# First attention: the reciprocal row sums as a diagonal matrix in the product that turns the probabilities

## What was changed

After the exponential, VectorE multiplies the 128x128 identity by the reciprocal row sums, which gives a diagonal matrix in one of four new buffers, in place of multiplying the probabilities. TensorE multiplies each 128-column piece of the raw exponentials with that diagonal, in place of a transpose against the identity. VectorE also waits until the product that last read the diagonal's buffer is done.

```diff
+        DI1 = [at(f"diag1_{i}", 96 + 0.5 * i, [P, P]) for i in range(4)]
...
                         for k in range(len(kts)):
-                            last = nc.tensor.transpose(b[:, k * P:(k + 1) * P], P1[slot_][:, k * P:(k + 1) * P], ident)
+                            last = mm(b[:, k * P:(k + 1) * P], P1[slot_][:, k * P:(k + 1) * P], DI1[slot_][:, :],
+                                      start=True, stop=True)
                         last.then_inc(filled, 1)
...
             def probabilities(j):
-                n, p = item1(j // 2)[4], P1[j % 4]
                 dve.wait_ge(a_exp, j + 1)
                 nc.vector.reciprocal(RR[j % 4], RS[j % 4]).then_inc(a_rr, 1)
                 dve.wait_ge(a_rr, j + 1)
-                ts(p[:, 0:n], p[:, 0:n], RR[j % 4], None, ALU.mult).then_inc(a_nrm, 1)
+                if j >= 4:
+                    dve.wait_ge(filled, fill_no(("a1t", j // 2 - 2, j % 2)))
+                ts(DI1[j % 4][:, :], ident, RR[j % 4], None, ALU.mult).then_inc(a_nrm, 1)
```

## The program it belongs to

```python
s = jnp.einsum('bhcd,bhicjd->bhcij', q_r, k_nb).astype(jnp.float32)
...
s = s + bias[None].astype(jnp.float32)
pr = jax.nn.softmax(s.reshape(B, H, GRID_W, kh * WIN_COLS), axis=-1)
...
return jnp.einsum('bhcij,bhicjd->bhcd', pr, v_nb)
```

## Baseline

| what | value |
|---|---|
| median of three runs | 2179.74 us |
| the profiled execution's own time | 2181.42 us |
| its span in the trace | 2179.6 us |
| TensorE matmuls busy, whole span | 1993.5 us (91%) |
| VectorE busy, whole span | 917.6 us (42%) |
| first attention, 122 to 212 us: TensorE / VectorE / ScalarE busy | 66.79 / 65.67 / 35.67 us of 90 |
| granted TensorE clock in 130 to 170 us | 0.50 |
| granted TensorE clock in 170 to 176, 176 to 182, 182 to 190, 190 to 200 us | 0.70, 0.72, 0.83, 0.84 |

### Its profile

How to read it: one execution, slowest core, us unless ns; L and a number is a source line. 1 busy time by engine, 2 the same in 40 slices (tenths; PEclk the granted TensorE clock), 3 DMA queues, 4 the chain that set the end, 5 groups by cost and what they waited for, 6 DMA issues and landing times.

```text
span 2179.6 us, 24073 instructions
## 1 busy us (share of the span) xinstructions
PE 1993.5 (91%) x9125; PEld 1175.5 (54%) x9125; DVE 917.6 (42%) x1483; ACT 567.4 (26%) x980; POOL 38.8 (2%) x40
## 2 busy tenths in 40 slices
PE   7977989999999999999999789999999998989798
PEld 6744733322222222222222377888888686867687
DVE  4876441111111111111111256475464768686963
ACT  4334321110011101001110244433232544453510
POOL 1050000000000000000000000000000000000000
PEclk9967999999999999999999998999999998989899
DMA  8441469999999999999999934454243222011010
GB/s 267 141 140 39 164 252 422 422 422 422 422 422 422 422 422 422 422 422 422 422 422 422 374 97 146 166 172 160 79 162 113 76 79 76 20 59 58 21 39 39
DMA packets 132040, 528.14 MB, mean 242 GB/s; under 512 B 9862, under 2 KB 55748, under 8 KB 82692
## 3 DMA queue, kind: packets, MB, share of 16 engines
q1 hardware_dynamic: 129348, 520.55, 60.6%
q0 software_dynamic: 1008, 3.52, 0.7%
q10 hardware_dynamic: 1616, 3.15, 0.4%
HBM read 524.95 MB, written 2.23 MB: 242 GB/s over the span
## 4 chain that ended last, share of the span: by engine, by line
PE 52%; DMA 33%; DVE 9%; issue 2%; ACT 2%; SPq 1%; DVEq 0%; ACTq 0%
DMA w_expert<-in_w_gate 16%; DMA w_expert<-in_w_up 15%; PE bank L794 7%; PE bank L795 7%; PE bank L796 7%; PE bank L983 6%; PE bank L814 5%; PE bank L816 5%; PE bank L815 5%; PE bank L826 1%; PE bank L993 1%; DMA raw<-in_w_ple_gate 1%; PE bank L1175 1%; DVE s L1675 1%; SPq L643 1%
## 5 line engine op out<-in xcount | busy, mean ns | idle before, releaser
L983 PE MATMUL bank<-w_expert,chosen 128*64 128x512 f32 x2048 | 483.7, 602 | 62.2 <-DMA w_expert<-in_w_up 46.0
L983 PEld LDWEIGHTS bank<-w_expert,chosen 128*64 128x64 f32 x2048 | 130.4, 136 | 395.6 <-issue 232.7
L1752 DVE TENSOR_TENSOR x_res<-x_res,bank 128x512 f32<-128x512 f32 x136 | 87.3, 683 | 428.5 <-PE bank L1002 408.2
L794 PE MATMUL bank<-act_hi,w_hi 128*128 128x512 f32 x608 | 248.6, 409 | 0.1
L1512 DVE TENSOR_TENSOR w_lo<-raw,w_hi 128x2048 fp32r<-128x2048 f32 x75 | 171.8, 2291 | 171.1 <-ACT w_hi L1200 171.1
L796 PE MATMUL bank<-act_hi,w_lo 128*128 128x512 f32 x608 | 237.8, 391 | 0.0
L795 PE MATMUL bank<-act_lo,w_hi 128*128 128x512 f32 x608 | 237.7, 391 | 0.0
L993 PE MATMUL bank<-w_expert,hidden_t 128*64 128x512 f32 x1024 | 229.9, 596 | 5.9 <-ACT hidden_t L1371 4.6
L1200 ACT CAST w_hi<-raw 128x2048 fp32r<-128x2048 f32 x75 | 142.9, 1905 | 172.3 <-PE bank L816 166.7
L1774 DVE TENSOR_TENSOR hidden_rows<-gate_silu,bank 128x512 f32<-128x512 f32 x32 | 20.6, 684 | 364.3 <-PE bank L983 364.3
L1574 DVE RECIPROCAL full<-full 128x512 f32<-128x512 f32 x38 | 127.3, 3349 | 64.0 <-ACT full L1254 64.0
(11 more groups left out here) (255 smaller groups left out, 2346.4 us busy)
## 6 DMA issues: line engine op xcount, KB each, us to landing
w_expert<-in_w_gate SPq DMA_DIRECT2D x128, 1024.0 KB, 24.9
w_expert<-in_w_up SPq DMA_DIRECT2D x128, 1024.0 KB, 26.5
w_expert<-in_w_down SPq DMA_DIRECT2D x128, 1024.0 KB, 26.2
raw<-in_a_w_in SPq DMA_DIRECT2D x24, 1024.0 KB, 5.4
raw<-in_b_w_in SPq DMA_DIRECT2D x16, 1024.0 KB, 5.3
raw<-in_a_ada_w SPq DMA_DIRECT2D x12, 1024.0 KB, 5.0
raw<-in_b_ada_w SPq DMA_DIRECT2D x12, 1024.0 KB, 6.1
raw<-in_kv_ada_w SPq DMA_DIRECT2D x8, 1024.0 KB, 5.4
```

The costliest lines, as they stand in the source:

```text
L794: mm(b[:, :], hi[:, cols], ah[:, kc, :], start=(kc == 0), stop=False)
L983: last = mm(PS[b0 + n][HALF[x], :], XE[:, k % 4, HALF[k // 4]], WE[place][:, r], start=(k == 0), stop=(k == KD - 1), skip_group_check=True)
L1752: tt(part, part, ps[:, :], ALU.add).then_inc(d_add, 1)
```

## A guess before measuring

The prediction took the first attention stage to be bound by a chain through several engines, no single one the limit; 6 us added on TensorE less 3.5 us saved on VectorE gave +2.5 us, so 2182.2 us, range 2176.5 to 2188.

## Measured

The edit hardly moved the run time (-0.22%).

The changed kernel takes 2175.59 us in the median of 20 runs (2173.09 to 2180.04), against 2180.35 us (2177.71 to 2184.68) for the kernel before in 20 runs. The ratio is 0.9978, 95% interval 0.9972 to 0.9985: 0.22% or 4.8 us faster (3.3 to 6.1). The profiled execution took 2175.45 us, with a span of 2173.6 us.

The account below looks back on a forecast made before the run.

Parts of the forecast that it names:

- 80 additional records on TensorE: First attention stage: products take two records where transposes take one; 10.4 us at full clock, 6 us on the path.
- 3.5 us saved on VectorE: First attention stage: 128-column diagonals replace wider scalings, saving 4.7 us of VectorE time, 3.5 us counted on the path.
- 0.15 us for each of 32 scalings: First attention stage: scaling of 256 or 384 columns at 0.43 us becomes a diagonal at 0.28 us.
- the first head's additional records were hidden: First attention steps: half of the additional records, the first head's, mostly hide under VectorE's work on the second head.
- the sign of the forecast: Whole kernel: a loss of 2.5 us; chance of slower by over 0.2% 0.30, within 0.2% 0.60.
- The way to a gain: First attention: denser TensorE work brings the full clock earlier, ending near 2174 us; faster by over 0.2% had chance 0.10.
- The strongest way to a loss: First attention at half clock: first head's products last 1.6 us, outlast VectorE's step, about 14 us on path, 2190 us.
- a ring of small instructions: First attention, sixteen two-head steps: scores, bias and row minimum, exponential, scaling, turning, next scores; no single engine the limit.

Follow-up runs that it names:

- one part alone: Kernel before, with a plain float32 product against the identity in place of each transpose, scaling as before: 2182.91 us, ratio 1.0013.
- the other alone: Changed kernel with transposes against the identity in place of the products, 128-column diagonal written but not used: 2177.79 us, ratio 0.9989.

## Afterwards

### Why the prediction was wrong

The prediction was 2182.2 us, a small loss of 2.5 us, with a range of 2176.5 to 2188; the kernel took 2175.59 us, 4.8 us less than before. The loss was a sum of two terms, 6 us for 80 additional records on TensorE less 3.5 us saved on VectorE. The step that failed is the first: the records were priced at the clock of the trace before, and the clock rose. Below, the stage (the first attention) is taken in three parts: the first six steps, beside which GpSimd works; the nine steps behind them, the quiet part; and the tail with the last step.

**Main cause.** VectorE's shorter scaling made the kernel faster. Kernels with the 128-column write took 2174.3 to 2177.8 us, whether TensorE then used one transpose, two transposes, the product, or a mix (those with transposes leave out the division by the row sums); kernels with the wide scaling took 2179.7 to 2180.4 us as before, 2181.4 us with every transpose issued twice, and 2182.9 us with the product. So at the same 160 records in TensorE the narrow write is worth 2182.9 - 2175.9 = 7.0 us with products and 2181.4 - 2176.5 = 4.8 us with doubled transposes, and with single transposes 2179.8 - 2177.8 = 2.0 us. In the profiled executions the stage took 92.5 us before and 94.1 and 95.0 us in the other two kernels with the wide scaling, and 86.4 to 88.3 us in all five executions with the narrow one. The gain isn't VectorE's own time alone: the narrow write came with a higher granted clock even where nothing else changed (0.73 over the stage against 0.63, with single transposes).

**The saving on VectorE was near in size, and had two effects beside it that stood in no term.** The prediction took 0.15 us for each of 32 scalings and let 3.5 of 4.7 us count as lying on the path. Where GpSimd is idle the instruction went from 0.35 us (256 columns) or 0.42 us (384) to 0.29 us, so 0.15 us was a little high; it stood in for the mean of the wide scalings, some of which run beside GpSimd. That the saving lies on the path was right: with products in both kernels and the granted clock at 1.00 in both, a step without folds shrank from 4.51 to 4.37 us, and the step behind it from 6.11 to 5.85 us, each by the shortening of both scalings. With the narrow write alone, beside single transposes, the kernel gained 2.0 us (0.4 to 4.4); beside 160 records it was worth more than the 3.5 us, as said above.

The first effect beside it is the clock, named above. The second lies in the part where GpSimd works: VectorE's folds, the same work in all these kernels, took 14.7 to 14.9 us there in the three kernels with the wide scaling and 12.6 us in all five executions with the narrow one, and 9.7 us behind that part in all eight. For the first fold the rows show how. Before:

```profile
127.29 1.06 POOL L725 TENSOR_TENSOR win<-win 128x525 f32<-128x525 f32 x1
127.29 1.60 DVE L1499 TENSOR_SCALAR ada_acc<-raw,stats 128x1024 f32<-128x1024 f32 x1
```

In the changed kernel:

```profile
126.64 0.74 DVE L1501 TENSOR_SCALAR ada_acc<-raw,stats 128x1024 f32<-128x1024 f32 x1
126.71 1.60 POOL L726 TENSOR_TENSOR win<-win 128x525 f32<-128x525 f32 x1
```

With the shorter scaling ahead of it the fold starts 0.07 us before GpSimd's instruction and takes 0.74 us; before, both started together and it took 1.60 us. With products in both, VectorE was busy 29.92 us in this part with the wide scaling and 28.04 us with the narrow one (1.88 us less), while the part shrank by 1.68 us, from 34.88 to 33.20 us.

**The cost of TensorE's additional records was priced at a clock that didn't stay.** The prediction put 6 us of 80 more records on the path. The prices and places it worked from hold: three pieces took 0.55 us as transposes and 0.94 us as products at the full clock, 0.90 and 1.65 us at the half clock, and in the same step without folds, with the narrow write and the clock at 1.00, the time was 4.09 us with transposes alone, 4.10 us with the product for the first head and 4.37 us with it for both. So the first head's additional records were hidden, as the prediction said, and the second head's cost 0.27 us there and 0.40 us in the step behind. At an equal clock that is more than the scalings save in these two steps (0.14 and 0.26 us), so there the sign of the forecast was right. But the clock wasn't equal. The product added alone cost 3.1 us in the median (0.7 to 5.0), and the stage of its profiled execution grew by 1.6 us, from 92.48 to 94.09 us. Beside the short scaling no cost shows in the kernel's time: 2175.6 and 2175.9 us with the product against 2177.8 us without, with intervals that overlap. The granted clock, 0.63 over the stage before, was 0.85 in the changed kernel, and the scores and value products around the turning got shorter (the value products, 160 records, from 19.2 to 14.2 us): TensorE was busy 65.37 us in the stage, less than the 69.96 us before, with 80 records more.

**The way to a gain was named, with a chance too small.** The prediction had "denser TensorE work might bring the full clock earlier, which would end near 2174 us", and gave a gain of over 0.2% a chance of 10%; the measured 0.22% (0.15 to 0.28) lies at the border of that class. The clock did rise. But it alone doesn't carry the gain: with the wide scaling, products or doubled transposes lifted the clock in the quiet part from 0.67 to 0.90 and 0.91, that part shrank by 1.3 and 1.9 us, the part ahead of it grew by 2.5 and 2.3 us, and the kernel was 3.1 and 1.6 us slower. In the quiet part the clock more than paid for the additional records, over the kernel it paid for a part of them, and VectorE's shorter write made the profit.

**The strongest way to a loss** was a backlog of the first head's products at the half clock that puts about 14 us on the path. In the changed kernel the clock wasn't halved in the quiet part (0.96), and that part shrank by 4.1 us. In the part beside GpSimd, at 0.69, the changed kernel's profile is slower than before, but only by 0.8 us.

**What stays open.** How the gain of the short scaling divides between VectorE's own time and the clock. In the quiet part of the changed kernel VectorE was busy 1.90 us less (33.45 to 31.55), and the part shrank by 4.08 us; with single transposes it was 2.06 us less, and the part shrank by 4.40 us. The clock, from 0.67 to 0.96 and 0.82, fits the rest, but no run held it fixed, and why it rose with single transposes isn't shown. The clock of a stretch differs between executions of one kernel too: the changed kernel had 0.96 and 0.90 in the quiet part of its two profiles, and 0.82 and 1.00 in the tail, which took 8.5 us at 1.00 and up to 12.9 us at 0.60 in the others.

Whether the narrow write is worth more with 160 records than with 80 is open as well. In the stage of the profiled executions it was worth 4.6 us with single transposes (92.48 to 87.92 us), 6.0 and 7.7 us with products (94.09 to 88.12 and 86.44 us) and 7.3 us with doubled transposes (94.95 to 87.70 us). The rest of the program, which no run changed, took between 2084 and 2089 us in these eight executions, so a difference of 2 us between two kernels with the same scaling can't be put down to how the probabilities are turned. And every kernel with the narrow write also has the four new buffers and reads the identity in place of the probabilities; no run separates these from the width.

### What to carry to other kernels

In a ring of small instructions that passes through several engines, price the wait and not the busy share: VectorE was busy for 72% of this stage (66.67 of 92.48 us), yet in a step without other work the time taken off its instruction ahead of the turning came off the step in full. Work that is added to TensorE where it idles between such steps shouldn't be priced at the clock of the trace before, since the added records can raise the granted clock for their neighbours; but that isn't a gain by itself, so measure the added work alone before counting on it. To see what an instruction costs apart from the clock, compare the same step of two kernels where both have the same granted clock: here that showed 0.27 us for records whose cost the kernel's time hid. And take the parts of a change one at a time: here one part alone loses 0.13%, the other alone gains 0.11%, and the two together gain 0.16 to 0.22%.

### What the runs showed of the hardware

Float32 transposes lifted the granted clock as plain products did. With every transpose issued twice, nothing else changed, the clock of the quiet part went from 0.67 to 0.91, and of the part ahead of it from 0.55 to 0.69; with products of the same record count it was 0.90 and 0.70. The Trainium skill, "TensorE: Matmul & The Clock Gate", section "Part 4: PE-mode transpose", says that the full clock doesn't engage for transposes, which don't count as busy work in the same way. For the float32 transposes of these runs the measurement disagrees with that, and the measurement decides.

A 128-column scaling on VectorE, 0.29 us by itself, took up to 1.25 us beside GpSimd. From the changed kernel's timeline:

```profile
149.40 1.26 POOL L734 TENSOR_TENSOR win<-win,cnt_row 128x512 f32<-128x512 f32 x1
...
149.49 1.25 DVE L1665 TENSOR_SCALAR diag<-const_early,stats 128x128 f32<-128x128 f32 x1
```

It starts 0.09 us behind GpSimd's instruction and ends 0.08 us behind its end. The Trainium skill, "SBUF — State Buffer", section "SBUF: two separate sides", describes the port pair that VectorE and GpSimd share as an exclusive lock that whichever starts first gets for its whole instruction, against VectorE's instructions of certain kinds. This row agrees with it, and so do the two orders of the first fold shown above. Such encounters kept the scaling's group long in sum, 13.1 us, where 32 x 0.29 = 9.3 us would be its time alone.
